# Cache tile stores on SyncE's queue, slots in the later heads' output rows, bias tables first

## The edit

Stores of tiles are issued by SyncE and no longer by GpSimd, with the same calls. The slots for tiles grow from 11 to 19: each of the twelve rows of `mixT` (one for each head) holds one, and `pick_slot` takes the one used least recently of those whose head is not yet written, in place of a fixed rotation. The output row of a head waits for its slot alone. The bias tables of the first two pairs stand before the first tile loads in the list. The cache part of pair 0 starts at 0.2 of its stage and no longer at 0.08. In the convolution's input, `cache_rows` and `tail` of a channel group stand behind the first product of the next group.

```diff
--- before.py
+++ after.py
@@ -230,7 +230,9 @@
 
     o_hc = o_hTc - R0
     o_mx = o_mix - R0
-    slot_at = [89600, 91648, 93696, o_mx + 16640, o_mx + 18688, o_mx + 20800, o_mx + 22848] + [o_hc + 16384 + 2048 * i for i in range(4)]
+    in_chunk = lambda c: o_mx + (2080 * c + 63) // 64 * 64
+    slot_at = [89600, 91648, 93696] + [in_chunk(c) for c in range(8, 12)] + [o_hc + 16384 + 2048 * i for i in range(4)] + [in_chunk(c) for c in range(8)]
+    slot_of = {c: 3 + c - 8 if c > 7 else 11 + c for c in range(12)}
     kv32 = [tile(f"kv32_{i}", 512, at=a).rearrange("p (x c) -> p x c", x=2) for i, a in enumerate(slot_at)]
     k16 = tile("k16", 1024, BF16, at=95744).rearrange("p (k c) -> p k c", k=4)
     v16 = tile("v16", 1024, BF16, at=97792).rearrange("p (k c) -> p k c", k=4)
@@ -280,8 +282,8 @@
     d_st = [G(f"d_st{i}", 16) for i in range(3)]
     d_v2, d_v3 = (G("d_" + n, 16) for n in "v2 v3".split())
     d_ts = [G(f"d_ts{i}", 16) for i in range(2)]
-    d_kl = [G(f"d_kl{i}", 16) for i in range(11)]
-    d_ks = [G(f"d_ks{i}", 16) for i in range(11)]
+    d_kl = [G(f"d_kl{i}", 16) for i in range(19)]
+    d_ks = [G(f"d_ks{i}", 16) for i in range(19)]
     d_wo = [G(f"d_wo{i}", 16) for i in range(2)]
     d_xr = [G(f"d_xr{i}", 16) for i in range(2)]
     d_yo = [G(f"d_yo{i}", 16) for i in range(2)]
@@ -621,10 +623,12 @@
             D[hd].T = s.load = d_T[hd % 2].next()
 
     slot_free2 = {}
+    busy = {}
 
     def row_free(hd):
 
-        return sum((slot_free2[i] for i in {8: (3, 4), 9: (3, 4), 10: (5, 6), 11: (5, 6)}.get(hd, ())), ())
+        assert slot_of[hd] not in busy
+        return slot_free2[slot_of[hd]]
 
     def attention(p):
         out = []
@@ -722,7 +726,7 @@
             f()
     x_end = (a_sq.now(), v_hb.now(), pe_x.now())
     kq_free[2] = x_end
-    slot_free2.update({i: x_end for i in range(7)})
+    slot_free2.update({i: x_end for i in (*range(7), *range(11, 19))})
     hth = add("hth", ev=x_ev[16])
     hth.done = v_hth.next()
     for b in range(4, 8):
@@ -735,13 +739,21 @@
 
 
     later = []
-    slots_of = [[0, 1, 2, 3, 4, 5, 6]] * 4 + [[0, 1, 2, 5, 6], [0, 1, 2, 7, 8, 9, 10]]
+    slot_used = [0] * 19
+
+    def pick_slot(p, n):
+
+        may = [0, 1, 2] + [slot_of[c] for c in range(2 * p + 2, 12)]
+        may += [slot_of[2 * p]] * (n < 5) + [slot_of[2 * p + 1]] * (n < 11) + [7, 8, 9, 10] * (p == 5 and n > 4)
+        i = min(may, key=lambda i: slot_used[i])
+        slot_used[i] = 28 * p + n + 1
+        return i
+
     ORDER = (3, 4, 5, 6, 0, 1, 2)
     CTL = []
     for p in range(6):
         for n, (b, ct) in enumerate((b, ct) for b in range(4) for ct in ORDER):
-            CTL.append(Step("tile", p=p, b=b, ct=ct, i=slots_of[p][n % len(slots_of[p])]))
-    busy = {}
+            CTL.append(Step("tile", p=p, b=b, ct=ct, i=pick_slot(p, n)))
     asked = [0]
 
     def load_tiles():
@@ -846,7 +858,7 @@
                 v16_free = (s.pe,)
                 pts_ring.freed[sc.pi] = (s.pe,)
                 if (b, u) == (3, 1):
-                    t = add("dfin", p=p, acc=s.acc[-1], gs=D[2 * p].gs, row=row_free(2 * p))
+                    t = add("dfin", p=p, acc=s.acc[-1], gs=D[2 * p].gs, row=row_free(2 * p) + row_free(2 * p + 1))
                     t.out = [v_fin.next() for _ in range(3)]
                     acc_free = (t.out[-1],)
             return f
@@ -949,9 +961,11 @@
         for cc in range(2):
             ccr_load(cc)()
         for cc in range(4):
-            out += long(cb(cc, 0), cb(cc, 1)) + short(cb(cc, 2), 736) + long(ca(cc, 0), ca(cc, 1)) + short(ca(cc, 2), 736)
-            out += short(cache_rows(cc)) + short(tail(cc))
-        return out
+            out += long(cb(cc, 0))
+            if cc:
+                out += short(cache_rows(cc - 1)) + short(tail(cc - 1))
+            out += long(cb(cc, 1)) + short(cb(cc, 2), 736) + long(ca(cc, 0), ca(cc, 1)) + short(ca(cc, 2), 736)
+        return out, short(cache_rows(3)) + short(tail(3))
 
     wo_done = [None, None]
 
@@ -969,9 +983,9 @@
     uf_done = {}
 
     copy_rate(22500)
-    load_tiles()
     bias(0)
     bias(1)
+    load_tiles()
     for p in range(6):
         A, after_A = attention(p)
         F = long(G_(2 * p, 0), G_(2 * p, 1), G_(2 * p + 1, 0), G_(2 * p + 1, 1)) + short(GS(p))
@@ -983,17 +997,17 @@
             F += long(KC(2 * n + 1, 0)) + short(KT(n, 1), 1024) + long(KC(2 * n + 1, 1, True))
             V = V_steps(n)
             cut = sum(c for _, c in F) / sum(c for _, c in F + V)
-            weave(F + V, (A, 0, cut), (after_A, cut, 1), (DD, 0.08 if p == 0 else 0, 1))
+            weave(F + V, (A, 0, cut), (after_A, cut, 1), (DD, 0.2 if p == 0 else 0, 1))
             flush()
         else:
             C_free = (pe_kt.now(), pe_ks.now(), v_cast.now(), *(g.now() for g in d_st))
             hTc_free = (pe_proj.now(), v_hth.now())
             slot_free2.update({i: hTc_free for i in range(7, 11)})
             load_tiles()
-            ci = conv_in()
+            ci, ci_end = conv_in()
             for q in range(2):
                 ci[8 + 10 * q:8 + 10 * q] = short(wo_quarter(0, q, hTc_free), 0)
-            F += ci
+            F += ci + ci_end
             cut = sum(c for _, c in F)
             cut = cut / (cut + 4 * 8192)
             rest = DD[weave(F, (A, 0, 1), (DD, 0, 1 / cut))[1]:]
@@ -1265,6 +1279,17 @@
                 else:
                     for x in range(2):
                         h.dma_start(out=kv32[t.i][:, x, :], in_=strided(ckv_d, t, x, 0, 0, 32)).then_inc(t.load[0], 16)
+            elif s.kind == "dstore":
+                t = s.t
+                e.wait_ge(t.load)
+                if t.ct > 2:
+                    r0 = 1536 + 128 * (t.ct - 3) - 4
+                    dst = kvs_d[t.b, r0:r0 + 128, :].rearrange("t (x c) -> t x c", x=2)[:, :, 256 * t.p:256 * t.p + 256]
+                    h.dma_start(out=dst, in_=kv32[t.i]).then_inc(t.kept[0], 16)
+                else:
+                    for x in range(2):
+                        for g0, g1 in (((0, 32),) if t.ct else ((1, 17), (17, 32))):
+                            h.dma_start(out=strided(kvs_d, t, x, -4, g0, g1), in_=kv32[t.i][4 * g0:4 * g1, x, :]).then_inc(t.kept[0], 16)
             elif s.kind == "ccrload":
                 e.wait_all(s.after)
                 h.dma_start(out=ccr[s.i][0:30], in_=cconv_d[:, :, 128 * s.cc:128 * s.cc + 128].rearrange("b t c -> t b c")).then_inc(s.load[0], 16)
@@ -1919,17 +1944,6 @@
             elif s.kind == "copy":
                 e.wait_all(s.after)
                 h.dma_start(out=blocks(kvs_d, s.at, 0), in_=blocks(ckv_d, s.at, 4)).then_inc(s.done[0], 16)
-            elif s.kind == "dstore":
-                t = s.t
-                e.wait_ge(t.load)
-                if t.ct > 2:
-                    r0 = 1536 + 128 * (t.ct - 3) - 4
-                    dst = kvs_d[t.b, r0:r0 + 128, :].rearrange("t (x c) -> t x c", x=2)[:, :, 256 * t.p:256 * t.p + 256]
-                    h.dma_start(out=dst, in_=kv32[t.i]).then_inc(t.kept[0], 16)
-                else:
-                    for x in range(2):
-                        for g0, g1 in (((0, 32),) if t.ct else ((1, 17), (17, 32))):
-                            h.dma_start(out=strided(kvs_d, t, x, -4, g0, g1), in_=kv32[t.i][4 * g0:4 * g1, x, :]).then_inc(t.kept[0], 16)
             elif s.kind == "perm":
                 e.wait_ge(s.ready)
                 e.wait_all(s.after)
```

## The program it belongs to

```python
def mixer_sublayer(x, conv_prefix, attend, ...):
    h = rms_norm(x, norm_pre)
    z = jnp.einsum('btd,de->bte', h, w_in)
    q, k, v, g_att, c_a, c_b, g_conv = jnp.split(z, SPLIT_POINTS, axis=-1)
...
    att = attend(q, k, v).reshape(N, T, D_ATTN)
    u = c_a * jax.nn.sigmoid(c_b)
    u_pad = jnp.concatenate([conv_prefix, u], axis=1)
    c = depthwise_causal_conv(u_pad, conv_dw_w, conv_dw_b)
    c = jax.nn.silu(layer_norm(c, conv_ln_g, conv_ln_b))
    c = jnp.einsum('btc,ce->bte', c, conv_pw_w) + conv_pw_b
    mix = jnp.concatenate([att * jax.nn.silu(g_att), c * jax.nn.silu(g_conv)], axis=-1)
    y = jnp.einsum('bte,ed->btd', mix, w_out)
    return x + rms_norm(y, norm_post), new_conv, new_kv

        kv_s.append(jnp.concatenate([buf, kvs], axis=1)[:, kvs.shape[1]:])
```

## Where the time went without the edit

| | before |
|---|---|
| time, median of 2 runs | 1138.32 us |
| profiled execution, its own time | 1136.1 us |
| its span, on the slowest core | 1134.5 us |
| TensorE busy | 1019.7 us (90%) |
| VectorE, ScalarE, GpSimd busy | 494.2, 415.3, 373.0 us |
| mean granted TensorE clock, that core | 0.960 |
| DMA of GpSimd's queue (q0) | 151.94 MB, 61.0% of 16 engines' span |
| DMA of SyncE's queue (q1) | 84.92 MB, 28.6% |
| tile loads, issue to landing | 10.5 us (256 KB), 9.6 us (128 KB) |
| tile stores, issue to landing | 11.1 us (256 KB), 8.4 us (128 KB) |

### Its profile

The page is one execution under the profiler, slowest core; times in us unless marked ns, Lnnn a source line. Parts: engine busy times, 40 slices in busy tenths (PEclk is TensorE's granted clock), DMA queues, the critical chain, the costliest instruction groups (busy, mean ns, idle before and its releaser), DMA issues.

```text
span 1134.5 us, 24271 instructions; the slowest of 8 cores (1117.5 to 1134.5 us)
## 1 busy us (share of the span) xinstructions
PE 1019.7 (90%) x8712; PEld 664.1 (59%) x8712; DVE 494.2 (44%) x908; ACT 415.3 (37%) x840; POOL 373.0 (33%) x641
## 2 busy tenths in 40 slices
PE   4697899897999899989999898979998889999996
PEld 2475556575567757676677656765654445444442
DVE  3354423534354343533354435433344555574333
ACT  4355434332444234433443244423332212443211
POOL 2004153335433562329241742345441320111110
PEclk9798999998999899999999899989999899999999
DMA  9859999999999999999999999899999999469998
GB/s 233 194 180 246 223 213 206 262 216 280 215 257 233 246 253 230 235 247 226 224 239 218 267 201 277 210 251 199 235 204 213 208 168 169 116 181 231 226 231 240
DMA packets 116363, 252.45 MB, mean 223 GB/s; under 512 B 17379, under 2 KB 74755, under 8 KB 112100
## 3 DMA queue, kind: packets, MB, share of 16 engines
q0 software_dynamic: 47440, 151.94, 61.0%
q1 hardware_dynamic: 55093, 84.92, 28.6%
q10 hardware_dynamic: 13712, 14.04, 4.1%
HBM read 214.92 MB, written 122.07 MB: 297 GB/s over the span
## 4 chain that ended last, share of the span: by engine, by line
PE 52%; DMA 31%; DVE 6%; issue 4%; ACT 3%; POOL 1%; ACTq 1%; SPq 1%; DVEq 0%; POOLq 0%
PE bank L1312 20%; PE bank L1309 16%; DMA kv<-ckv 9%; DMA kvo<-st 6%; DMA kvs<-kv 4%; DMA xr<-xo 4%; DMA wbf<-win 4%; PE bank L1441 4%; PE bank L1357 2%; PE bank L1504 2%; DMA y<-yo 2%; PE bank L1403 1%; PE bank L1469 1%; DMA xt<-xo 1%; DVE hb L1731 1%
## 5 line engine op out<-in xcount | busy, mean ns | idle before, releaser
L1312 PE MATMUL bank<-hTo,wbf 128*128 128x512 bf16 (+1 forms) x1728 | 285.2, 315 | 4.8 <-DVE sg L1668 2.5
L1312 PEld LDWEIGHTS bank<-hTo,wbf 128*128 128x128 bf16 x1728 | 128.1, 98 | 133.7 <-issue 17.4
L1309 PE MATMUL bank<-wbf,hTo 128*128 128x256 bf16 x1536 | 185.6, 281 | 11.3 <-DMA wbf<-win 9.7
L1309 PEld LDWEIGHTS bank<-wbf,hTo 128*128 128x128 bf16 x1536 | 153.2, 101 | 34.8 <-issue 12.6
L1932 POOL DMA_DIRECT2D kvs<-kv x192 | 106.5, 588 | 138.6 <-DMA kv<-ckv 137.6
L1921 POOL DMA_DIRECT2D kvs<-ckv x96 | 58.5, 614 | 258.8 <-PE bank L1309 74.1
L1928 POOL DMA_DIRECT2D kvs<-kv x96 | 67.7, 773 | 198.7 <-DMA kv<-ckv 183.8
L1769 DVE SCALAR_TENSOR_TENSOR bank<-bank,Tt 128x512 f32<-128x512 f32 (+2 forms) x132 | 84.6, 647 | 82.3 <-PE bank L1333 39.3
L1610 ACT ACTIVATE Pt<-bank 128x512 bf16<-128x512 f32 (+2 forms) x132 | 73.6, 558 | 96.9 <-DVE bank L1769 93.9
L1309 PE MATMUL bank<-wbf,hTc 128*128 128x256 bf16 x768 | 98.6, 293 | 0.0
L1312 PE MATMUL bank<-hTc,wbf 128*128 128x512 bf16 x384 | 88.2, 384 | 1.2 <-DVE hTc L1738 1.0
(11 more groups left out here) (167 smaller groups left out, 1372.1 us busy)
## 6 DMA issues: line engine op xcount, KB each, us to landing
kvs<-ckv POOLq DMA_DIRECT2D x96, 576.0 KB, 14.4
wbf<-win POOLq DMA_DIRECT2D x60, 512.0 KB, 14.3
kv<-ckv SPq DMA_DIRECT2D x96, 256.0 KB, 10.5
kvs<-kv POOLq DMA_DIRECT2D x96, 256.0 KB, 11.1
kv<-ckv SPq DMA_DIRECT2D x144, 128.0 KB, 9.6
kvo<-st ACTq DMA_DIRECT2D x48, 256.0 KB, 8.6
kvs<-kv POOLq DMA_DIRECT2D x96, 128.0 KB, 8.4
V<-Vn POOLq DMA_DIRECT2D x168, 64.0 KB, 6.7
```

The lines of the kernel that those rows point to most:

```text
L1309: ins = h.matmul(bk(s.b)[0:n, dst:dst + 256], src[:, k, t0:t0 + n], wbf[w.j][:, k, :], start=(k == 0), stop=(k == 15), skip_group_check=many)
L1312: ins = h.matmul(bk(s.b)[:, dst:dst + n], wbf[w.j][:, k, coff:coff + 128], src[:, k, t0:t0 + n], start=(k == 0), stop=(k == 15), skip_grou ...
```

## A guess before measuring

The prediction took TensorE to set the pace, with DMA engines having little room. From 1138.3 us it took 24 us of removed waits and added 10 us given back, forecasting 1124 us, 1103 to 1143 us 8 times in 10.

## Measured

About level: a run takes 0.44% more time than it did.

The changed kernel takes 1141.96 us (median of 43 runs) against 1137.44 us of the kernel before (42 runs). The ratio is 1.0044, 95% interval 1.0027 to 1.0061: a small loss, clear of the noise, where 1124 us were forecast. The medians are over all runs; the ratio compares undisturbed ones.

What follows compares the result with a forecast made beforehand.

Steps and rivals of the forecast that it cites:

- TensorE sets the pace: From 520 to 820 us TensorE was said to bound the kernel, with some 10 to 14 us idle in each stage.
- GpSimd's queue was held up by its stores: Tile stores there waited 183.8 and 137.6 us, weight loads and copies queued behind; moving the stores takes this off the queue.
- TensorE's wait for a weight unit: TensorE waited 9.7 us for a weight unit; 5 us of it were counted as removed, by estimate.
- the 34.0 us of waits behind ScalarE: TensorE's waits for probabilities (20.1 us) and the cache part's transposed keys (13.9 us); 7 us counted as removed.
- I count 12 of the 20.2 us: TensorE's wait for the cast of a cache key tile, 20.2 us, was to shrink by 12 us.
- The 10 us given back to contention: With DMA shares of 0.95 to 0.99 and loads sharing SyncE's queue with stores, some gaps return elsewhere: 10 us lost.
- more slots let loads run further ahead: More tile slots were to let loads run further ahead, though slots hardly grow in the last two head pairs; no separate size.
- The strongest way to the other side: SyncE's in-order queue stands on stores, loads come late, waits grow 27 us, kernel takes 1165 us; slower by over 2%: 0.08.

## Afterwards

### Why the prediction was wrong

The main cause of the outcome: in the stage of head pair 5, tile loads and tile stores share SyncE's queue while large transfers, two loads of output weights of 1 MB each among them, run from GpSimd's queue. Some tile loads come too late: TensorE's wait for the cast of a key tile in this stage grew from 0.8 to 16.6 us, and the stage takes 124.2 us where it took 114.3 us (means of 8 cores). That eats the 8.9 us gained in pairs 1 to 4, and 2.8 us lost in pair 0 make the kernel 0.44% slower. It is shown from both sides. With pair 5's stores alone back on GpSimd that wait is 1.4 us and the ratio to the kernel before is 0.9966 (0.9937 to 0.9996) in place of 1.0044; with the two weight loads alone moved behind the stage the wait is 0.3 us and the ratio 0.9881 (0.9844 to 0.9917), while the same move in the kernel before gives 1.0021 (0.9993 to 1.0049).

Point by point:

- That TensorE sets the pace and has 10 to 14 us of idle time in each 150 us was right; pairs 1 to 4 gained 8.9 us in all.
- That GpSimd's queue was held up by its stores, 183.8 and 137.6 us, was right, and both waits vanished. But removing them had a small price to win: TensorE's wait for a weight unit, 9.7 us, of which 5 were to go, was 11.2 us after. The queue that had waited so long was seldom the one that TensorE waited for.
- Of the 34.0 us of waits behind ScalarE, 7 us were counted as removed; 14.1 us went (19.9 us left on that core). In pair 0 part of this is an exchange: the waits behind ScalarE there fell from 6.4 to 2.5 us while the key wait rose from 3.9 to 11.0 us (means of 8 cores). That rise is in every kernel with the bias tables first and the later start of pair 0's cache part (9.5 to 12.8 us), also with the stores back on GpSimd, and in none without them (2.1 to 4.1 us). Which of the two does it was not separated.
- The step that failed is "I count 12 of the 20.2 us", the wait for the cast of a key tile. It grew to 49.7 us: 34.0 us of it in 700 to 920 us, where it had been 12.5 us, and 11.2 us in 140 to 280 us, where it had been 2.9 us. The term had the wrong sign.
- The 10 us given back to contention had no place named. The place was the last pair. There SyncE's time in DMA issues went from 25.9 to 89.2 us of the stage, single issues lasted up to 8.05 us in the stretch that was looked at, where 2.3 us had been the longest of any tile load on that core, and one load landed 30.71 us after its issue while TensorE stood 18.4 us.
- That more slots let loads run further ahead failed in this combination. From a tile's load issue to its cast it was 23.3 us before in pair 0 and 24.7 us after. In the changed kernel with all stores back on GpSimd's queue it was 45.6 us, but pair 0 was 6.8 us longer (133.6 us against 126.8 us). That kernel begins with a long burst of loads, which is a likely reason, not a shown one. The changed kernel with the old 11 slots has the ratio 1.0048 (1.0017 to 1.0078), so nothing that the slots are worth beside the moved stores could be measured.
- The strongest way to the other side named the mechanism, loads stuck behind a store in an in-order queue, but not its size. It had the 54.2 us of key and ScalarE waits grow by 27 us; they grew by 15.4 us, to 69.6 us, as the key wait rose by 29.5 us and the others shrank. The kernel lost 5 us (1165 us had been named), and the range held the measured time only because gains and losses of about 10 us each nearly cancelled.

How a queue gets its part of the DMA engines can be read from the packets of the trace, summed by queue. On the profiled core SyncE's queue moved 63 and 34 GB/s in the two stretches of 10 us from 830 us on, GpSimd's 117 and 135. Before, it was 28 and 35 against 121 and 149, though SyncE's queue then had only loads to carry. Giving the queue twice the work did not give it more of the engines in the second of these stretches. There SyncE's queue moved 334 packets with a mean of 1.0 KB and GpSimd's 314 with a mean of 4.3 KB; before, 344 and 348 (packets of 512 B and more). So in this stretch each queue moved about as many packets as the other, and SyncE's smaller ones brought it a fourth of the bytes. It isn't always so: from 830 to 840 us it was 619 against 286 packets in the changed kernel. The move also changed the stores themselves: GpSimd's queue carried them in 10704 packets of 4096 B, SyncE's carries the same bytes in 42816 packets of 1024 B. The Trainium skill, page "DMA: Bandwidth & Descriptors", section "Queues, rings and completion order", says that each DMA engine takes turns between the queue rows that have work, a packet at a time. The trace agrees as far as the two queues moved nearly equal numbers of packets in that stretch; it doesn't show the single turns.

What stays open is how the harm divides within the queue: SyncE standing on a store until its tile has landed (21.5 us from 700 to 920 us on the profiled core), the stretched issues, and this part of the DMA engines. No run changed the size of the packets alone.

### What to carry to other kernels

Before DMA issues are moved from one engine's queue to another's, look at what is urgent in the queue that takes them, and in what packets each queue carries them: here GpSimd's 321 us of waiting cost TensorE little, while SyncE's queue carried the loads that TensorE needs within 25 us. Judge such a move stage by stage, where buffers are few and large transfers run beside it; one stage lost what four had won, and putting that stage's stores back alone turned the loss into a gain. More buffers can help only if the queue that fills them has time to run ahead, and even then they did not here. A deeper start is a burst of loads: with the bias tables behind it TensorE waited 9.3 us for the probabilities of pair 0, with the tables in front 0.9 us (means of 8 cores).

### What the runs showed of the hardware

An issue of a DMA on SyncE is not of fixed length. On the profiled core of the kernel before, the median issue of a tile load took 0.56 to 0.58 us and the longest 2.3 us; with the stores in the same queue the longest took 8.5 us.

The burst of first loads with 19 slots shows the same without any store in the queue: six issues took 22.14 us. So stores aren't needed for it. A full queue goes with it: counting what SyncE had issued and what had not yet landed, in rows of at most 1 KB (a tile has 256), the changed kernel has 1412 tile issues with fewer than 1024 rows outstanding, the longest 2.71 us, and 2812 with more, 196 of them over 3 us and the longest 10.67 us (8 cores). In the kernel before with 19 slots alone it is 1380 issues, at most 2.92 us, and 540, of which 55 took over 3 us. A full queue isn't enough by itself: in the kernel before, 268 issues had 1024 rows or more outstanding, and none took over 1.63 us.

The DMA engines' share can fall while the loads get later: 0.87 in the changed kernel from 820 to 900 us, 0.99 before. With TensorE standing for 18.4 us until 858.76 us, its granted clock was at the lower level, 1.2 GHz, from 842.95 to 863.43 us and at 2.4 GHz behind that. So the mean granted clock in the 20 us from 850 us on was 0.66, and 0.91 before.
